# Mixer B of an encoder layer: exponentials as the stationary operand, values with a ones column moved, 1024 queries per exponential

### What does this kernel compute?

```python
def gqa_block_attention(q, k, v):
    ...
    def block(qblk):
        sc = jnp.einsum('bkgqd,bksd->bkgqs', qblk, k).astype(jnp.float32) * scale
        p = jax.nn.softmax(sc, axis=-1)
        return jnp.einsum('bkgqs,bksd->bkgqd', p.astype(v.dtype), v)
```

### What was edited?

The score tile covers 1024 queries of a head (two matmuls into two PSUM banks), and one exponential covers both banks. The exponentials become the stationary operand, 128 queries at a time, and the values are moved, with a 129th column of ones beside them, so that one matmul gives output and denominator; eight of these take the place of two pairs of the former ones. The sum now has queries on the partitions; eight accumulators share three PSUM banks, which are opened by a matmul with a block of zeros. At the end of a head VectorE copies them out, takes the reciprocal, multiplies, TensorE transposes the eight blocks, and VectorE copies the result. The diff, cut to its core (the waits on b_fin in the stage behind count 8 in place of 32, and a block of zeros is set at the start):

```diff
-    V_B = pl.t("VB", [128, 64, 256], BF16)
+    VW = 130
+    V_B = pl.t("VB", [128, 64, 2, VW], BF16)
...
-    b_E = [pl.t("bE", [128, 512], BF16) for _ in range(4)]
-    b_rec = pl.t("brec", [128, 512])
+    b_E = [pl.t("bE", [128, 1024], BF16) for _ in range(4)]
+    b_o = pl.t("bo", [128, 8, 130])
+    b_rec = pl.t("brec", [128, 8])
+    b_on = pl.t("bon", [128, 8, 128], BF16)
...
-            e.activation(out=V_B[:, 4 * C + j, :], in_=bank(1 + j)[:, 256:512], func=AF.Copy,
+            e.activation(out=V_B[:, 4 * C + j, :, 0:128],
+                         in_=bank(1 + j)[:, 256:512].rearrange("p (h d) -> p h d", h=2), func=AF.Copy,
...
+        e.memset(V_B[:, :, :, 128:129], 1.0).then_inc(sm("k_one"), 1)
...
-    NB = 16 * 64
+
+
+    NB = 8 * 64
+    def b_acc(qs):
+        return bank(4 + qs // 3)[:, (qs % 3) * 160:(qs % 3) * 160 + 129]
...
     def pe_b_scores(e, n):
-        a, kt = n // 64, n % 64
-        h, qc = a // 2, a % 2
-        if n >= 4:
-            e.wait_ge(sm("b_E"), n - 3)
-        e.matmul(bank(n % 4), KT_B[:, h // 4, kt * 128:(kt + 1) * 128], QT_B[:, h, qc * 512:(qc + 1) * 512],
-                 start=True, stop=True).then_inc(sm("b_qk"), 1)
+        h, kt = n // 64, n % 64
+        if n >= 2:
+            e.wait_ge(sm("b_E"), n - 1)
+        for qc in range(2):
+            ins = e.matmul(bank(2 * (n % 2) + qc), KT_B[:, h // 4, kt * 128:(kt + 1) * 128],
+                           QT_B[:, h, qc * 512:(qc + 1) * 512], start=True, stop=True)
+        ins.then_inc(sm("b_qk"), 1)
+
+    def pe_b_values(e, n):
+        h, kt = n // 64, n % 64
+        e.wait_ge(sm("b_E"), n + 1)
+        for qs in range(8):
+            if kt == 0 and qs % 3 == 0:
+                if h >= 1:
+                    e.wait_ge(sm("b_ev"), 3 * (h - 1) + qs // 3 + 1)
+                e.matmul(bank(4 + qs // 3), zeros_bf, QT_B[:, h, 0:512], start=True, stop=False)
+            ins = e.matmul(b_acc(qs), b_E[n % 4][:, qs * 128:(qs + 1) * 128], V_B[:, kt, h // 4, 0:129],
+                           start=False, stop=(kt == 63 and qs in (2, 5, 7)))
+        ins.then_inc(sm("b_pv"), 1)
+
+    def pe_b_transpose(e, h):
+        e.wait_ge(sm("b_on"), h + 1)
+        if h >= 1:
+            e.wait_ge(sm("b_fin"), h)
+        for qs in range(8):
+            ins = e.transpose(bank_bf(7)[:, qs * 128:(qs + 1) * 128], b_on[:, qs, :], ident_bf)
+        ins.then_inc(sm("b_tr"), 1)
 
     def pe_mixer_b(e):
         wait_keys(e)
+        e.wait_ge(sm("k_one"), 1)
+        e.wait_ge(sm("zeros"), 1)
         e.wait_ge(sm("q_T"), 64)
-        for a in range(16):
-            kv = a // 8
-            pso, psd = (4, 5) if a % 2 == 0 else (6, 7)
-            for kt in range(64):
-                n = 64 * a + kt
-                if kt == 0:
-                    for m in range(3):
-                        pe_b_scores(e, n + m)
-                if kt + 3 < 64:
-                    pe_b_scores(e, n + 3)
-                if kt == 0 and a >= 2:
-                    e.wait_ge(sm("b_fin"), 2 * (a - 1))
-                e.wait_ge(sm("b_E"), n + 1)
-                e.matmul(bank(pso), V_B[:, kt, kv * 128:(kv + 1) * 128], b_E[n % 4], start=(kt == 0), stop=(kt == 63))
-                e.matmul(bank(psd), ones_bf, b_E[n % 4], start=(kt == 0), stop=(kt == 63)).then_inc(sm("b_pv"), 1)
+        pe_b_scores(e, 0)
+        for n in range(NB):
+            if n + 1 < NB:
+                pe_b_scores(e, n + 1)
+            if n >= 1:
+                pe_b_values(e, n - 1)
+            if n >= 64 and n % 64 == 8:
+                pe_b_transpose(e, n // 64 - 1)
+        pe_b_values(e, NB - 1)
+        pe_b_transpose(e, 7)
 
     def act_mixer_b(e):
         wait_keys(e)
...
             e.wait_ge(sm("b_qk"), n + 1)
             if n >= 4:
                 e.wait_ge(sm("b_pv"), n - 3)
-            e.activation(out=b_E[n % 4], in_=bank(n % 4), func=AF.Exp, scale=SCALE).then_inc(sm("b_E"), 1)
+            e.activation(out=b_E[n % 4], in_=psA[:, 1024 * (n % 2):1024 * (n % 2) + 1024], func=AF.Exp,
+                         scale=SCALE).then_inc(sm("b_E"), 1)
 
     def dve_mixer_b(e):
-        for a in range(16):
-            h, qc = a // 2, a % 2
-            pso, psd = (4, 5) if a % 2 == 0 else (6, 7)
-            e.wait_ge(sm("b_pv"), 64 * (a + 1))
-            if a >= 1:
-                e.wait_ge(sm("b_fin"), 2 * a)
-            e.reciprocal(b_rec, bank(psd)).then_inc(sm("b_fin"), 1)
-            e.wait_ge(sm("b_fin"), 2 * a + 1)
-            e.tensor_tensor(mixB[:, h, qc * 512:(qc + 1) * 512], bank(pso), b_rec, ALU.mult).then_inc(sm("b_fin"), 1)
+        for h in range(8):
+            e.wait_ge(sm("b_pv"), 64 * (h + 1))
+            if h >= 1:
+                e.wait_ge(sm("b_on"), h)
+            for g in range(3):
+                m = 3 if g < 2 else 2
+                e.tensor_copy(b_o[:, 3 * g:3 * g + m, 0:129],
+                              bank(4 + g)[:, 0:160 * m].rearrange("p (s d) -> p s d", s=m)[:, :, 0:129]
+                              ).then_inc(sm("b_ev"), 1)
+            e.wait_ge(sm("b_ev"), 3 * (h + 1))
+            e.reciprocal(b_rec, b_o[:, :, 128]).then_inc(sm("b_rec"), 1)
+            e.wait_ge(sm("b_rec"), h + 1)
+            if h >= 1:
+                e.wait_ge(sm("b_tr"), h)
+            e.tensor_tensor(b_on, b_o[:, :, 0:128], b_rec.unsqueeze(2).to_broadcast([128, 8, 128]),
+                            ALU.mult).then_inc(sm("b_on"), 1)
+            e.wait_ge(sm("b_tr"), h + 1)
+            e.tensor_copy(mixB[:, h, :], bank_bf(7)).then_inc(sm("b_fin"), 1)
```

More of the change, by code:

```diff
@@ L103, in build_program @@
     ident_bf = pl.t("ident", [128, 128], BF16)
+    zeros_bf = pl.t("zeros", [128, 128], BF16)
     g1T = pl.t("g1T", [128, 16])
@@ L318, in dve_window @@
     def dve_window(e):
+        e.memset(zeros_bf, 0.0).then_inc(sm("zeros"), 1)
         e.memset(ones_bf, 1.0).then_inc(sm("ones"), 1)
@@ L792, in act_mixer_b @@
                 e.wait_ge(sm("b_pv"), n - 3)
-            e.activation(out=b_E[n % 4], in_=bank(n % 4), func=AF.Exp, scale=SCALE).then_inc(sm("b_E"), 1)
+            e.activation(out=b_E[n % 4], in_=psA[:, 1024 * (n % 2):1024 * (n % 2) + 1024], func=AF.Exp,
+                         scale=SCALE).then_inc(sm("b_E"), 1)
     def dve_mixer_b(e):
-        for a in range(16):
-            h, qc = a // 2, a % 2
-            pso, psd = (4, 5) if a % 2 == 0 else (6, 7)
-            e.wait_ge(sm("b_pv"), 64 * (a + 1))
-            if a >= 1:
-                e.wait_ge(sm("b_fin"), 2 * a)
-            e.reciprocal(b_rec, bank(psd)).then_inc(sm("b_fin"), 1)
-            e.wait_ge(sm("b_fin"), 2 * a + 1)
-            e.tensor_tensor(mixB[:, h, qc * 512:(qc + 1) * 512], bank(pso), b_rec, ALU.mult).then_inc(sm("b_fin"), 1)
+        for h in range(8):
[16 more added lines that the diff above has]
+            e.tensor_copy(mixB[:, h, :], bank_bf(7)).then_inc(sm("b_fin"), 1)
     def sp_out(e):
         e.wait_ge(sm("b_pv"), NB)
-        e.wait_ge(sm("b_fin"), 32)
+        e.wait_ge(sm("b_fin"), 8)
         e.dma_start(out=acc, in_=x_own.rearrange("(tt p) d -> p tt d", p=128)).then_inc(sm("o_x"), 16)
```

### Where does the old version spend its time?

The page is one execution under the profiler, slowest core; times in us unless marked ns, Lnnn a source line. Parts: engine busy times, 40 slices in busy tenths (PEclk is TensorE's granted clock), DMA queues, the critical chain, the costliest instruction groups (busy, mean ns, idle before and its releaser), DMA issues.

```text
span 5166.5 us, 62858 instructions; the slowest of 8 cores (5141.1 to 5166.5 us)
## 1 busy us (share of the span) xinstructions
PE 3965.8 (77%) x21336; PEld 1883.6 (36%) x21336; DVE 2004.0 (39%) x5400; ACT 1572.9 (30%) x2439; POOL 145.5 (3%) x215
## 2 busy tenths in 40 slices
PE   1245777777466699999659777677876999898998
PEld 1113444443233344444224333333332444343443
DVE  4441333334333300000122987888712333333245
ACT  2111222222466688888021222222210000000001
POOL 0000000000000000000000000000000000000000
PEclk6578999999788799999879988888878999999999
DMA  5403111110455300000652344444477665756474
GB/s 132 102 0 49 19 19 19 19 25 1 135 173 173 106 1 1 1 1 1 130 127 52 77 97 108 121 97 100 101 141 160 109 126 100 133 91 132 78 131 130
DMA packets 383042, 428.71 MB, mean 83 GB/s; under 512 B 140048, under 2 KB 328848, under 8 KB 379280
## 3 DMA queue, kind: packets, MB, share of 16 engines
q0 software_dynamic: 120368, 168.34, 20.4%
q1 hardware_dynamic: 262368, 256.35, 17.0%
HBM read 519.59 MB, written 73.40 MB: 115 GB/s over the span
## 4 chain that ended last, share of the span: by engine, by line
PE 58%; DVE 18%; DMA 11%; issue 6%; ACT 5%; another core or an unknown queue 1%; SPq 1%; DVEq 0%; ACTq 0%; POOLq 0%
PE psB L1257 15%; PE psA L952 11%; PE psB L784 4%; PE psB L785 4%; PE psA L765 4%; DMA Gc<-Gd 4%; DMA kxst<-xT 4%; DVE A L1082 4%; PE psA L467 3%; PE psA L477 3%; DVE A L1081 2%; PE psA L830 2%; PE psA L913 2%; DMA nxst<-xT 2%; PE psB L513 2%
## 5 line engine op out<-in xcount | busy, mean ns | idle before, releaser
L952 PE MATMUL psA<-h2T,UT 128*128 128x512 bf16 x4096 | 976.4, 400 | 48.0 <-DMA UT<-UT_l 48.0
L1257 PE MATMUL psB<-Vs,AT 128*128 128x512 bf16 x4096 | 919.0, 385 | 99.2 <-DVE acc L1300 69.3
L964 ACT ACTIVATE ge<-psA 128x512 bf16<-128x512 f32 x256 | 152.7, 597 | 1563.7 <-PE psA L952 1534.6
L1257 PEld LDWEIGHTS psB<-Vs,AT 128*128 128x128 bf16 x4096 | 403.4, 99 | 604.4 <-issue 139.2
L952 PEld LDWEIGHTS psA<-h2T,UT 128*128 128x128 bf16 x4096 | 416.1, 102 | 569.4 <-issue 181.7
L793 ACT ACTIVATE bE<-psA 128x512 bf16<-128x512 f32 x1024 | 599.3, 599 | 70.9 <-PE psA L765 22.0
L1300 DVE TENSOR_TENSOR acc<-psB,acc 128x512 f32<-128x512 f32 x512 | 349.9, 691 | 658.7 <-PE psB L1257 658.3
L784 PE MATMUL psB<-bE,VB 128*128 128x512 bf16 x1024 | 388.9, 380 | 4.5 <-ACT bE L793 4.5
L785 PE MATMUL psB<-bE,ones 128*128 128x512 bf16 x1024 | 388.8, 380 | 0.0
L765 PE MATMUL psA<-QTB,KTB 128*128 128x512 bf16 x1024 | 381.8, 381 | 1.2 <-DVE KTB L733 1.2
L566 DVE SCALAR_TENSOR_TENSOR aP<-aE,valid,mask 128x512 bf16<-128x512 bf16 x320 | 223.8, 747 | 306.5 <-ACT aE L538 300.2
(11 more groups left out here) (161 smaller groups left out, 3468.7 us busy)
## 6 DMA issues: line engine op xcount, KB each, us to landing
kxst<-xT SPq DMA_DIRECT2D x32, 2048.0 KB, 14.4
UT<-UT_l POOLq DMA_DIRECT2D x128, 512.0 KB, 6.7
Vs<-V_l POOLq DMA_DIRECT2D x64, 1024.0 KB, 9.7
Gd<-Gs SPq DMA_DIRECT2D x8, 4096.0 KB, 17.8
Gc<-Gd SPq DMA_DIRECT2D x128, 256.0 KB, 8.8
nxst<-xT SPq DMA_DIRECT2D x12, 2048.0 KB, 12.0
Ad<-ge SPq DMA_DIRECT2D x88, 256.0 KB, 6.1
AT<-Ad SPq DMA_DIRECT2D x11, 2048.0 KB, 12.8
```

What stands on the lines that cost most here:

```text
L952: ins = e.matmul(bank(2 + half), UT[c % NUT][:, dk, :], h2T[:, dk, half * 512:(half + 1) * 512], start=(dk == 0), stop=(dk == 15))
L1257: ins = e.matmul(bank(4 + kv % 4), AT[v % 2][:, j, tt * 128:(tt + 1) * 128], Vs[vs % NVS][:, j, :], start=(j == 0), stop=(j == GRP - 1))
```

### How long did it take before?

| what | before |
|---|---|
| time, median of 3 runs | 5499.78 us (5200.35 to 5604.19) |
| time of the profiled execution | 5168.07 us |
| its span, slowest core | 5166.5 us |
| TensorE matmul busy, whole span | 3965.8 us (77%) |
| ScalarE busy, whole span | 1572.9 us (30%) |
| VectorE busy, whole span | 2004.0 us (39%) |
| three matmul lines of mixer B (L765, L784, L785), 1024 each | 381.8, 388.9, 388.8 us |
| exponential of mixer B (L793), 1024 | 599.3 us, 599 ns each |

### Faster or slower?

Run time went down by 3.3%.

The kernel is faster. The ratio of its time to that of the kernel before is 0.967, with a 95% interval of 0.958 to 0.976. So taken, the changed kernel took 4998 to 5021 us and the kernel before 5166 to 5200 us.

What follows compares the result with a forecast made beforehand. TensorE bound mixer B, with ScalarE next: 532 us of steps plus 16 us of head ends made 548 us in place of 667. Taking that 119 us gain from the 5500 us median gave 5380 us, range 5030 to 5450 us.

Steps and rivals of the forecast that it cites:

- TensorE bound the stage, ScalarE would after it: Mixer B: TensorE, with matmuls filling 198.77 of 200 us, is the bound before the change; ScalarE becomes it after.
- The short matmuls cost their columns: Mixer B, TensorE: eight 129-column matmuls at 61 ns cost about 490 ns; with scores, 0.92 us per step against 1.30.
- The counter-case: Mixer B: the 58 ns exponential-tile load can't hide; step 1.38 us, stage 723 us, time about 5556 us; slower had chance 0.07.
- The step of 1.04 us: Mixer B: 1022 ns per 1024-column exponential plus waiting, set at 1.04 us per step, 532 us for 512.
- The comparison inside ScalarE: Mixer B, ScalarE: one activation of 1024 columns from PSUM takes 1022 ns where two of 512 take 1198.
- Head ends: Mixer B, eight head ends: accumulators are copied out and opened again before the next sums, 2 us each, 16 us.
- The sum: Mixer B, whole stage: about 548 us in place of 667, 119 us less.
- the gain lies on the path: Mixer B: all 119 us shorten the kernel, since stages follow one another and no DMA is under way in this one.

### Why was the prediction right, and where its sizes were off?

Here a step is one block of 128 keys for 1024 queries, and the stretch is the time from the first to the last start of mixer B's exponentials.

**The cause.** The kernel is faster because mixer B no longer sends 512 columns per block of 512 queries through TensorE for the softmax denominators. With that matmul taken away alone, in the old form, the stretch fell from 669.6 to 520.9 us; the new values with the old exponential width gave 521.3 us; both parts of the change gave 503.4 us. Of 166 us, 148 come from the matmul and 18 from the width on top of it. The width alone, with the ones matmul kept, gave 6 us. TensorE's step itself became 0.42 us shorter (1.30 to 0.88 us), about 215 us over 512 steps; the stage could not use all of it, because ScalarE became the slower engine.

**TensorE bound the stage, ScalarE would after it: right.** The prediction read the full TensorE (198.77 of 200 us) as the bound and named ScalarE as the next one. With half the exponentials left out of the changed kernel the stretch fell from 503.4 to 466.7 us, with half the value matmuls left out only to 498.5 us.

**The short matmuls cost their columns: right.** The prediction set 61 ns for a value matmul of 129 columns and 0.92 us for TensorE's step; with half the exponentials left out, so that TensorE did not wait for ScalarE, they took 56 ns and 0.88 us. The counter-case, that the load of each exponential tile could not hide behind so short a matmul, did not come true: 56 ns hold the matmul and its load.

**The step of 1.04 us: too long, the term that was mis-sized.** The prediction took an exponential of 1024 columns at its recorded 1022 ns and added something for waits, 532 us in all. Back to back they start 0.956 us apart (26 in 24.92 us, less the 1.02 of the last, over 25), so 511 steps cost about 489 us; inside a head next to no wait comes on top. The duration of a record was taken for the pace of a stream, though a group row of the kernel before would have warned, that of mixer A's exponentials:

```profile
L538 ACT ACTIVATE aE<-psA 128x512 bf16<-128x512 f32 x320 | 179.0, 600 | 239.9 <-PE psA L490 235.0 <-DVE aP L566 3.9 <-issue 0.3
```

These 320 lasted 600 ns each and kept ScalarE busy for only 179.0 us, 559 ns each. The Trainium skill has this in "ScalarE: Activation LUTs", section "What ACT_TABLE_LOAD costs": activations that follow each other overlap by about 93 ns. The traces agree in kind, with 66 ns at 1024 columns and 104 ns at 512.

**The comparison inside ScalarE: also off.** The prediction set one activation of 1022 ns against two of 599, a gain of 0.18 us. By pace it is 0.956 against 2 x 0.493, 0.03 us. The width looked like 15% of ScalarE's time and is 3% of it.

**Head ends: 16 us estimated, right in size, but by luck.** No row stood behind the 2 us each. ScalarE's idle time in the whole stage was 13.4 us, 12.1 of it for late scores: about 9.8 at the seven changes of head and 2.3 at the start of the stage.

**The sum.** The stage was to lose 119 us (667 to 548) and lost 164.6 us from its first score to its last result (677.5 to 512.9 us); 43 us of the difference is the step. That the gain lies on the path was right: the time fell by about as much, from 5166 to 5200 us to 4998 to 5021 us, and no closer comparison is possible, since the stage's start moves by some 20 us from core to core. The forecast of 2.2% faster became 3.3% (2.4 to 4.3%). The time itself, 5380 us, was worked out from a median of 5500 us, far above the 5166 to 5200 us that the ratio compares; the median after is 5017 us, 13 us under the low end of the range. The forecast lay 363 us too high: 46 of them are the gain that was set too small, and nearly all the rest is the median that it started from. Taken from the profiled execution, 5168 us, the same 119 us would have given 5049 us.

### What carries over to other kernels?

Where a matmul with a block of ones makes softmax denominators and TensorE sets the pace, the sum was nearly free as one more column of the values, with the probabilities as the stationary operand: eight matmuls of 129 columns took 0.45 us where four of 512 took 0.86 us, and the values alone would have needed two of these, 0.43 us. First look at how far the next engine is behind: TensorE's own time for 128 keys and 1024 queries went from 1.30 to 0.88 us, the stage's only to 0.96, where ScalarE took over. Price that engine by the distance of starts in a stretch where it runs without a gap, not by the mean duration of one record: ScalarE looked 11% free before the change (178.69 us busy of 200), and by the pace that the changed kernel showed with 512-column exponentials (0.986 us for two, in a step of 1.30) it was 24% free.

### What did the runs show of the hardware?

- The record of an activation is longer than its share of a stream, and by how much depends on the width: 1022 ns recorded and 956 ns apart at 1024 columns, 597 and 493 ns at 512. In the old kernel without its ones matmul the records even grew to a median of 938 ns while they started 0.49 us apart; why is not known.
- Busy time does not name the bound when two engines are close: after the change TensorE showed 198.0 of 200 us and ScalarE 194.0, yet ScalarE set the pace and TensorE had 8% of its step free (0.88 of 0.956 us). Taking work from each of them in turn showed it: with half the exponentials left out the stretch fell from 503.4 to 466.7 us, with half the value matmuls left out to 498.5 us.
- A matmul of 129 columns with its own 128 x 128 weights went by in 56 ns at a granted clock of 1.00, in a stream of eight, although the load's own record lasts 98 ns (with half the exponentials left out, so that TensorE did not wait).
